# Expert weights in a ring of seven raw and four split slots, with the first sixteen expert units in another order

**Profiler page.** The page is one execution under the profiler, slowest core; times in us unless marked ns, Lnnn a source line. Parts: engine busy times, 40 slices in busy tenths (PEclk is TensorE's granted clock), DMA queues, the critical chain, the costliest instruction groups (busy, mean ns, idle before and its releaser), DMA issues.

```text
span 1451.3 us, 18488 instructions
## 1 busy us (share of the span) xinstructions
PE 1399.9 (96%) x6701; PEld 1132.5 (78%) x6701; DVE 1161.0 (80%) x951; ACT 973.4 (67%) x887; POOL 53.0 (4%) x45
## 2 busy tenths in 40 slices
PE   9999999999999999999999899999899999999996
PEld 8888788888888777777777777777777777777775
DVE  7464455555697788999889899889889998999996
ACT  5444444343466657887778788778778878887885
POOL 1000000000000130000000000000000000000000
PEclk9999999999999999999999999999999999999998
DMA  9744545554454059999999999999999999999992
GB/s 385 286 172 160 176 150 211 190 189 159 175 203 175 1 201 378 406 401 401 401 385 409 362 396 401 402 397 393 383 388 394 398 413 373 421 422 421 408 394 114
DMA packets 64495, 453.25 MB, mean 312 GB/s; under 512 B 7168, under 2 KB 7296, under 8 KB 11040
## 3 DMA queue, kind: packets, MB, share of 16 engines
q1 hardware_dynamic: 61456, 440.86, 77.5%
q0 software_dynamic: 2816, 11.18, 2.0%
q10 hardware_dynamic: 144, 0.09, 0.0%
HBM read 445.55 MB, written 6.55 MB: 312 GB/s over the span
## 4 chain that ended last, share of the span: by engine, by line
PE 60%; DVE 22%; ACT 8%; issue 8%; DMA 2%; POOL 0%; ACTq 0%; DVEq 0%; SPq 0%
DVE w_lo L1229 18%; PE psum L1828 16%; PE psum L1830 15%; PE psum L1829 15%; ACT w_hi L853 8%; PE psum L2246 3%; PE psum L2193 2%; PE psum L2194 2%; DMA raw<-in_moe_w_down 1%; PE psum L1874 1%; PE psum L1876 1%; PE psum L1875 1%; DVE actB_lo L1609 1%; PE psum L1884 1%; PE psum L1906 0%
## 5 line engine op out<-in xcount | busy, mean ns | idle before, releaser
L1229 DVE TENSOR_TENSOR w_lo<-raw,w_hi 128x2048 fp32r<-128x2048 f32 (+1 forms) x420 | 945.8, 2274 | 197.5 <-ACT w_hi L853 192.9
L853 ACT CAST w_hi<-raw 128x2048 fp32r<-128x2048 f32 (+1 forms) x420 | 793.3, 1901 | 260.2 <-PE psum L1830 229.0
L1828 PE MATMUL psum<-w_hi,actA_hi 128*128 128x512 f32 (+1 forms) x864 | 345.2, 400 | 22.8 <-DVE w_lo L1229 19.0
L1829 PE MATMUL psum<-w_lo,actA_hi 128*128 128x512 f32 (+1 forms) x864 | 334.6, 387 | 0.0
L1830 PE MATMUL psum<-w_hi,actA_lo 128*128 128x512 f32 (+1 forms) x864 | 334.1, 387 | 0.0
L1828 PEld LDWEIGHTS psum<-w_hi,actA_hi 128*128 128x128 f32 x864 | 162.8, 188 | 85.6 <-DVE w_lo L1229 52.5
L1830 PEld LDWEIGHTS psum<-w_hi,actA_lo 128*128 128x128 f32 x864 | 162.8, 188 | 34.1
L2193 PE MATMUL psum<-w_hi,actB_hi 128*128 128x512 f32 x448 | 180.3, 403 | 8.5 <-issue 7.2
L1829 PEld LDWEIGHTS psum<-w_lo,actA_hi 128*128 128x128 f32 x864 | 163.1, 189 | 29.5
L2194 PE MATMUL psum<-w_lo,actB_hi 128*128 128x512 f32 x448 | 176.2, 393 | 0.0
L1828 PE MATMUL psum<-w_hi,actB_hi 128*128 128x512 f32 x408 | 165.5, 406 | 0.6 <-DVE w_lo L1229 0.3
(11 more groups left out here) (241 smaller groups left out, 1011.1 us busy)
## 6 DMA issues: line engine op xcount, KB each, us to landing
raw<-in_moe_w_gate SPq DMA_DIRECT2D x112, 1024.0 KB, 7.8
raw<-in_moe_w_up SPq DMA_DIRECT2D x112, 1024.0 KB, 7.9
raw<-in_moe_w_down SPq DMA_DIRECT2D x112, 1024.0 KB, 7.7
raw<-in_ret_w_in SPq DMA_DIRECT2D x22, 1024.0 KB, 10.8
raw<-in_ffn_w_gate SPq DMA_DIRECT2D x11, 1024.0 KB, 4.7
raw<-in_ffn_w_up SPq DMA_DIRECT2D x11, 1024.0 KB, 4.7
raw<-in_ffn_w_down SPq DMA_DIRECT2D x10, 1024.0 KB, 4.7
raw<-in_ret_w_out SPq DMA_DIRECT2D x8, 1024.0 KB, 4.7
```

The lines of the kernel that those rows point to most:

```text
L853: nc.scalar.copy(w_hi[:, u % SPLIT_SLOTS, 0:size], raw[:, u % RAW_SLOTS, 0:size]).then_inc(sem["hi_ready"], 1)
L1229: nc.vector.tensor_tensor(w_lo[:, slot, 0:size], raw[:, u % RAW_SLOTS, 0:size], as_f32(w_hi[:, slot, 0:size]), ALU.subtract).then_inc(sem[ ...
L1828: nc.tensor.matmul(dst, l_hi[:, k, cols], r_hi[:, kk, rcols], start=first, stop=False)
L1829: nc.tensor.matmul(dst, l_hi[:, k, cols], r_lo[:, kk, rcols], start=False, stop=False)
```

**Timings so far.**

- time, median of 3 runs: 1456.51 us (1453.23 to 1458.24)
- profiled execution: 1453.18 us, span 1451.3 us
- PE busy: 1399.9 us (96%)
- DVE busy: 1161.0 us (80%)
- ACT busy: 973.4 us (67%)
- HBM: 445.55 MB read, 312 GB/s over the span
- chain that ended last: PE 60%, DVE 22%, ACT 8%, issue 8%, DMA 2%

**Reference program.**

```python
def swiglu(h, w_gate, w_up, w_down):
    return (jax.nn.silu(h @ w_gate) * (h @ w_up)) @ w_down

def moe_swiglu(h, w_router, w_gate, w_up, w_down):
    logits = (t @ w_router).astype(jnp.float32)
    top_vals, top_idx = lax.top_k(logits, TOP_K)          # 2 of 8
    top_w = jax.nn.softmax(top_vals, axis=-1)
    gates = jnp.sum(jax.nn.one_hot(top_idx, N_EXPERTS) * top_w[..., None], axis=1)
    for e in range(N_EXPERTS):
        out = out + swiglu(t, w_gate[e], w_up[e], w_down[e]) * gates[:, e:e + 1]

def layer_1(x):                                            # x: (1, 256, 1024)
    x = x + diff_attention(rms_norm(x), k, v, ...)
    return rms_norm(x + moe_swiglu(rms_norm(x), ...))      # D_FF_EXPERT = 3584
```

**Modification.** The expert part of the stream gets a seventh raw slot (in the attention's `work` area) and a fourth split slot (in areas that end before it); the dense part keeps six and three. Small tiles that lay there move. The first 16 expert units come in another order: eight units of the long expert (gate and up of steps 0 and 1), which need no ranking, are loaded first, then the short expert's gate, the first down of the long one, and the rest. On VectorE the routing arithmetic moves behind the low parts of nine expert units, and the short expert's rows behind the routing arithmetic.

```diff
 RAW_SLOTS = 6
 SPLIT_SLOTS = 3
-START_SPLIT = 3
+EXPERT_RAW = 7
+EXPERT_SPLIT = 4
 FIRST_UNITS = 4
 AHEAD = SPLIT_SLOTS - 1
+EXPERT_AHEAD = EXPERT_SPLIT - 1
...
+    def slot_of(u, dense, expert):
+        return u % dense if u < n_dense else (u - n_dense) % expert
+
+    def slot_before(u, dense, expert):
+
+        return u - expert if u - n_dense >= dense else u - dense
...
+        raw_at = [raw[:, r, :] for r in range(RAW_SLOTS)] + [work[:, 6400:6400 + UNIT]]
+        hi_at = [w_hi[:, r, :] for r in range(SPLIT_SLOTS)] + [w_hi_last[:, :]]
+        lo_at = [w_lo[:, r, :] for r in range(SPLIT_SLOTS)] + [w_lo_last[:, :]]
...
         def _(sp):
             w = Count()
+            def slot_free(u):
+                if u == n_dense + RAW_SLOTS:
+                    sp.wait_ge(sem["pe_done"], w.pe("o_turn", 1, 0))
+                elif u >= RAW_SLOTS:
+                    sp.wait_ge(sem["lo_ready"], w.at("lo_ready", slot_before(u, RAW_SLOTS, EXPERT_RAW) + 1))
...
+            FIRST = [(kind, 0, n, half) for n in range(2) for kind in ("gate", "up") for half in range(2)]
+            FIRST += [(*one, half) for half in range(2) for one in (("gate", 1, 0), ("down", 0, 0))]
+            FIRST += [(kind, 1, n, half) for kind, n in (("up", 0), ("gate", 1)) for half in range(2)]
...
-            first_units = step_units(0) + step_units(1)
-            load_units(n_dense, first_units[:4], [None, None])
+            load_units(n_dense, FIRST[:8], [None, None])
             sp.wait_ge(sem["ranked"], 1)
             short_first = sp.value_load(expert_ids[0:1, 3 * EXPERT_PAIRS:3 * EXPERT_PAIRS + 1], min_val=0, max_val=N_EXPERTS - 1)
-            load_units(n_dense + 4, first_units[4:], [None, short_first])
+            load_units(n_dense + 8, FIRST[8:], [None, short_first])
...
-                    act.wait_ge(sem["raw_in"][u % RAW_SLOTS], w.at("raw_in", 16 * (u // RAW_SLOTS + 1)))
+                    act.wait_ge(sem["raw_in"][slot_of(u, RAW_SLOTS, EXPERT_RAW)], w.at("raw_in", 16 * raw_loads(u)))
                     if u >= SPLIT_SLOTS:
-                        act.wait_ge(sem["pe_done"], w.at("pe_done", unit_done(u - SPLIT_SLOTS)))
-                    nc.scalar.copy(w_hi[:, u % SPLIT_SLOTS, 0:size], raw[:, u % RAW_SLOTS, 0:size]
-                                   ).then_inc(sem["hi_ready"], 1)
+                        act.wait_ge(sem["pe_done"], w.at("pe_done", unit_done(slot_before(u, SPLIT_SLOTS, EXPERT_SPLIT))))
+                    nc.scalar.copy(hi_of(u)[:, 0:size], raw_of(u)[:, 0:size]).then_inc(sem["hi_ready"], 1)
...
             lo_through(used + AHEAD)
-            long_rows_rest(("gather",), 0, 0)
+            for g in range(2):
+                long_rows_rest(("gather",), g, 0)
+            dve.sem_inc(sem["short_out"], 2)
+            lo_through(used + SPLIT_SLOTS)
             in_rank_order(place_ranked, place)
...
-            long_rows_rest(("gather",), 1, 0)
-            dve.sem_inc(sem["short_out"], 2)
-            lo_through(used + SPLIT_SLOTS)
+            dve.wait_ge(sem["y_done"], 16 * 4)
+            lo_through(n_dense + 4 + EXPERT_AHEAD)
+            long_product("first", 0)
+            lo_through(n_dense + 6 + EXPERT_AHEAD)
+            long_turn_rest("first", 0)
             dve.wait_ge(sem["gap_exp"], 1)
...
             choose(0, 0)
             rest_of_current(0)
 
+            lo_through(n_dense + 7 + EXPERT_AHEAD)
+            dve.wait_ge(sem["short_rows_hi"], 2)
+            for g in range(2):
+                short_rows_rest(bank(("short_gather",)).rearrange("p (c n) -> p c n", n=SHORT)[:, 4 * g:4 * g + 4, :], g, 0)
+            lo_through(n_dense + 8 + EXPERT_AHEAD)
+            long_product("first", 1)
+            lo_through(n_dense + 14 + EXPERT_AHEAD)
+            keep_slots(("slots",), False)
+            lo_through(n_dense + 15 + EXPERT_AHEAD)
+            short_product("first", 0)
+            lo_through(n_dense + 16 + EXPERT_AHEAD)
+            short_rest(0)
+            long_turn_rest("first", 1)
...
+            def first_steps(units):
+
+                for n in range(2):
+                    for half in range(2):
+                        if n == 0:
+                            pe.wait_ge(sem["long_lo"], half + 1)
+                        long_hidden(("first", "long_gate", n), half, units)
+                    if n:
+                        turn_hidden("first", 0)
+                    for half in range(2):
+                        long_hidden(("first", "long_up", n), half, units)
+                short_gather(("short_gather",))
+                for half in range(2):
+                    pe.wait_ge(sem["short_rows_lo"], half + 1)
+                    short_hidden(("first", "short_gate", 0), half, units)
+                    long_down("first", 0, half, units)
+                for half in range(2):
+                    short_hidden(("first", "short_up", 0), half, units)
+                slot_sums(("slots",), 0)
+                short_hidden(("first", "short_gate", 1), 0, units)
+                fold("first", 0)
+                short_hidden(("first", "short_gate", 1), 1, units)
+                turn_hidden("first", 1)
```

More of the change, by code:

```diff
@@ L396, in down_unit, with first_steps @@
         o.unit(*([(*key, half)] if s == STEPS - 1 else []))
+    def first_steps():
+        for n in range(2):
+            o.open(("first", "long_gate", n), G0, ("long_sil", n + 1))
+            o.unit()
+            o.unit(("first", "long_gate", n))
+            if n:
+                o.open(("first", "long_turn", 0), T0, ("long_turn_lo", 1))
+                o.group(("first", "long_turn", 0))
+            o.open(("first", "long_up", n), U0, ("long_hid", n + 1))
+            o.unit()
+            o.unit(("first", "long_up", n))
+        o.open(("short_gather",), T1, ("short_rows_lo", 2))
+        o.group(("short_gather",))
+        o.open(("first", "short_gate", 0), G0, ("short_gate", 1))
+        open_down(("first", "long_down"), (C0, C1), "long_out", 0)
+        o.unit()
+        down_unit(("first", "long_down_end"), 0, 0)
+        o.unit(("first", "short_gate", 0))
+        down_unit(("first", "long_down_end"), 0, 1)
+        o.open(("first", "short_up", 0), U0, ("short_up", 1))
+        o.unit()
+        o.unit(("first", "short_up", 0))
+        o.open(("slots",), T1, ("kept", 1))
+        o.group(("slots",))
+        o.open(("first", "short_gate", 1), G0, ("short_gate", 2))
+        o.unit()
+        o.open(("first", "short_fold", 0), T0, ("short_hid", 1))
+        o.group(("first", "short_fold", 0))
+        o.unit(("first", "short_gate", 1))
+        o.open(("first", "long_turn", 1), T0, ("long_turn_lo", 2))
+        o.group(("first", "long_turn", 1))
     def expert_step(at, n):
[L399 to L402, removed]
+        o.open((at, "short_up", n - 1), U0, ("short_up", n))
+        o.unit()
         o.open((at, "long_gate", n), G0, ("long_sil", n + 1))
         o.unit()
-        if short:
-            o.unit((at, "short_up", n - 1))
+        o.unit((at, "short_up", n - 1))
         if n == STEPS:
@@ L420, in expert_step @@
             open_down((at, "short_down"), (G1, U1), "short_out", 2)
-        if short_down:
-            down_unit((at, "short_down_end"), n - 2, 0)
+        down_unit((at, "short_down_end"), n - 2, 0)
         o.unit((at, "long_up", n))
-        if n == 0:
-            o.open(("slots",), T0, ("kept", 1))
-            o.group(("slots",))
         if n == 5 and at == "pair":
@@ L435, in expert_step @@
             o.group((at, "long_rows", 0))
[L436 to L443, removed]
+        down_unit((at, "short_down_end"), n - 2, 1)
+        o.open((at, "short_fold", n - 1), T0, ("short_hid", n))
+        o.group((at, "short_fold", n - 1))
+        if n == STEPS + 1:
+            open_down((at, "long_down"), (C0, C1), "long_out", 2)
+        down_unit((at, "long_down_end"), n - 1, 0)
         if n == STEPS - 1 and at == "pair":
@@ L448, in expert_step @@
         o.unit()
-        if short:
-            down_unit((at, "long_down_end"), n - 1, 1)
+        down_unit((at, "long_down_end"), n - 1, 1)
         o.unit((at, "short_gate", n))
@@ L471, in expert_end @@
             o.group((at, "combine", q))
-    for n in range(2):
-        expert_step("first", n)
+    first_steps()
     o.last[G1], o.last[U1] = ("short_out", 1), ("short_out", 2)
@@ L500, in stream, with raw_loads @@
     last_units = len(order.last_units)
-    assert ITEM_UNITS % RAW_SLOTS == 0 and ITEM_UNITS % SPLIT_SLOTS == 0
+    assert ITEM_UNITS % EXPERT_RAW == 0 and ITEM_UNITS % EXPERT_SPLIT == 0
+    assert n_dense % RAW_SLOTS == 0 and n_dense % SPLIT_SLOTS == 0
+    def slot_of(u, dense, expert):
+        return u % dense if u < n_dense else (u - n_dense) % expert
+    def slot_before(u, dense, expert):
+        return u - expert if u - n_dense >= dense else u - dense
+    def raw_loads(u):
+        if u < n_dense:
+            return u // RAW_SLOTS + 1
+        turn, slot = divmod(u - n_dense, EXPERT_RAW)
```

(170 more changed lines are left out.)

54 lines of the change are left out of this document (24 added, 30 removed).

**Outcome.** Faster: a run takes 3.4% less time than it did.

The changed kernel takes 1405.28 us (median of four executions, 1402.96 to 1406.24) beside 1455.26 us for the kernel before (median of four): ratio 0.9656, 95% interval 0.9637 to 0.9675, so 50 us faster. The forecast was 1444 us in a range of 1422 to 1454.

The account below looks back on a forecast made before the run. The prediction took full DMA engines at 399 GB/s to bound each step at 31.5 us. It counted 5 us for the start and 7 us for smoothing: 1456.5 - 12 = 1444 us, between 1422 and 1454.

Parts of the forecast that it names:

- The step that failed: Steady expert steps, 640 to 1400 us: DMA engines full at 399 GB/s, so twelve units cost 31.5 us a step.
- the smoothing of all steps: In the 28 expert steps, extra slots fill small DMA gaps: 0.25 us each, 7 us counted.
- the contrary sign: Split ring nearly as tight: TensorE waits 59.6 us for low parts, ScalarE only 3.0 us for loads.
- that case: Expert steps: if the split ring sets the pace, up to 1.5 us a step returns, 42 us.
- its low end: Fast end of the predicted range, 1422 us, given by the split ring setting the pace.
- the weaker sign: Split ring: ScalarE waits 92.7 us for TensorE to free a split slot.
- The start: Around 500 to 540 us: two more slots let two units be fetched earlier, 2 x 2.63 = 5.3 us, counted as 5.
- stand after its eighth unit: At the start, TensorE probably idles some microseconds behind the moved routing arithmetic, about what it loses now.
- The rival: Loads stay at 399 GB/s; routing arithmetic stalls TensorE, then loads, about 10 us: 1461 us; slower given 0.10.

**Why the forecast fell short.**

**Main cause.** The fourth split slot, with ScalarE and VectorE working one unit further ahead, as it allows. With it alone on top of the new order the kernel took 1408.32 us (ratio 0.969 to the kernel before); with the seventh raw slot alone on top of that order 1452.63 us (0.9991), with the order alone 1453.32 us (0.999). The expert steps became 1.58 us shorter (32.30 to 30.71 us), which over 26 steps is 41.2 of the 50.4 us of span; 5.9 us came behind the last step and 3.3 us at the start.

**The mechanism.** A split slot is held from the rounding on ScalarE to the last product on TensorE. In one turn, seen in the chain of a kernel with three split slots, 4.9 us pass from TensorE's last product of a unit to its first product with the next unit in that slot (908.2 to 913.04 us): 1.91 us rounding, 2.30 us for the low part, the rest a small operation of ScalarE in front and hand-over. In that time TensorE has the units of the other two slots: by 0.23 us a product, an estimate of 2.8 us for a long one of twelve products and 1.8 us for a short one of eight, 4.6 us together. That is just too little, and such turns leave small gaps.

This turn is one of the short ones: the middle one of the 256 turns from 640 to 1340 us of the kernel before took 5.5 us, and many hold other work, as VectorE's small operations between the low parts (two of 0.68 us and two of 0.41 us in each step). With four slots three units stand against a turn, 6.4 to 7.4 us by the same estimate. The traces bear it out: from 640 to 1340 us TensorE started 101 of 256 units within 0.15 us of the end of their low part in the kernel before, that is, it stood ready for them, and 8 of 269 after. TensorE's largest wait for low parts was 59.6 us before and 3.5 us after, over about the same stage.

**The step that failed.** The forecast took the DMA share of 1.00 at 399 GB/s as proof that the loads bound each step at 31.5 us, and gave the smoothing of all steps 7 us, where the 26 steps gained 41.2 us. It was not proof: with every expert load cut to half, the kernel before still took 1446.45 us, 32.02 us a step, and the changed kernel moves 419 GB/s at a share of 1.01. The forecast had the contrary sign in its hands: ScalarE waited only 3.0 us for loads, while TensorE waited 59.6 us for low parts. It priced that case well (42 us, from steps of 31.5 against 30 us; the measured steps were 32.30 and 30.71 us, each some 0.8 us longer, so the difference came out right), but as the low end and not as the likeliest case, and its low end left part of the price out: 1456.5 - 42 is 1414.5 us, not 1422. Where loads set the pace, the engine that takes them has to wait for them, and ScalarE did not.

ScalarE's 92.7 us of waiting for split slots is the weaker sign: in the changed kernel with half loads it still waited 48.8 of 700 us for them, while TensorE was busy for 698.06 us. The Trainium skill, Perfetto Trace Analysis, section "Identifying the Most-Contended Engine", says to judge DMA by HBM utilization and not by occupancy, which with 16 engines misleads; this case agrees (share 1.00 at 399 GB/s and 1.01 at 419). Its section "Optimization Strategy" says that the same gap repeating on the engine that should be full can mean too few buffers; the gaps before TensorE's units in the kernel before (97 waits of at most 1.2 us between 540 and 1400 us) were such.

**The start.** The two more slots were forecast to let two units be fetched earlier, for 5 us; the second step did end 3.3 us earlier, but not for that reason, so the nearness of the two numbers is luck. With seven raw and three split slots the loads ran early too (316 GB/s from 500 to 510 us, 0 before), and yet the second step ended at 577.2 us, against 577.1 us before. With the new order alone it ended at 576.4 us, with six raw and four split slots at 573.9 us: in these traces, one of each kernel, 0.7 us come with the order and nearly all of the rest with the fourth split slot.

The forecast also had TensorE stand after its eighth unit, for about the 2 us that it lost before, because the routing arithmetic now comes before the short expert's rows. The size was about right, 1.78 us, the reason only in part. The timeline of TensorE after (start, duration, and in brackets the idle time before it and what ended it) has the gap at its first short product:

```profile
551.85 0.50 PE L2273 MATMUL psum<-w_hi,actB_hi 128*128 128x512 f32 x1 [1.78 <-DVE actB_hi L1671]
```

VectorE ended the routing arithmetic at 549.2 us, before TensorE had finished gathering the rows (550.1 us); the rows then waited for their rounding on ScalarE and for one low part on VectorE, which ran until 551.4 us.

**A term that was missing.** The end behind the last step shrank from 34.5 to 28.6 us. It is 34.5 us in all four kernels here with three split slots and 28.6 us in all three with four, whatever the loads, so it is the same cause.

**The rival** (routing arithmetic that stalls TensorE and then the loads by about 10 us, giving 1461 us) did not come: the order alone, with the routing arithmetic in its new place, took 1453.32 us and is no slower than before.

**Left open.** Whether the seventh raw slot adds anything beside the fourth split slot: 1408.32 us without it and 1405.28 us with it, but the intervals of the two ratios (0.9665 to 0.9716 and 0.9637 to 0.9675) overlap. The four executions of each only just do not (1406.29 to 1410.57 and 1402.96 to 1406.24 us), so a gain of some 3 us is possible and not shown. The fourth split slot with the old order of units was not tried, nor the slot without the further working ahead that it allows.

**What to carry to other kernels.**

A busy share of 1.00 on the DMA engines doesn't show that the loads set the pace; see whether the engine that takes the loads ever waits for them, and halve the bytes to be sure. For a ring of buffers, look at the wait of the last engine for its input (TensorE for low parts here: 59.6 us, then 3.5), more than at the wait of the first one for a free slot, which can be long with the last engine full. In a ring of n slots, compare the time from a slot's last use to its next use with the work that the other n - 1 slots give the consumer: three slots here gave about 4.6 us for turns of 4.9 us and more, and one more slot was worth 3%. Where two rings follow each other, more slots in the one that isn't waited for gain nothing measurable (1452.63 against 1453.32 us here).

**What the runs showed of the hardware.**

The DMA share is not proportional to the bytes: 0.64 at 206 GB/s in the kernel before with half loads, 1.00 at 399 with whole ones, 1.01 at 419 in the changed kernel; why, no run here shows. In the long stage of the changed kernel the rate stood near 420 GB/s in most slices, and at 428 GB/s in the 10 us from 570 to 580. Three engines that hold each other up by fractions of a microsecond in a ring of buffers left TensorE 96% busy on the page, though 50 us of the span could still go.
